# Decoder trunk on one core: branch C's first gated row and sample state moved ahead of the decays, two slab splits moved earlier

### What does this kernel compute?

```python
# branch C, prompt, in chunks; branch C, sample, one step:
diff = where(tri, bcum[:, :, None] - bcum[:, None, :], -inf)
A = sum(qi[:, :, None] * ki[:, None] * exp(diff), axis=-1)
o = einsum('btsh,bshv->bthv', A, vi) + einsum('bthk,bhkv->bthv', qi * exp(bcum), S)
...
S = exp(ft)[..., None] * S + kt[..., :, None] * vt[..., None, :]
o = einsum('bhk,bhkv->bhv', qt, S)
# the merge of the branches:
mix = (gates[:, :, 0] * (h_a @ w_pa) + gates[:, :, 1] * (h_b @ w_pb) + gates[:, :, 2] * (h_c @ w_pc))
```

### What does the change do?

In VectorE's list the split for `P00` is asked for after the queries are spread, and `gated(0)` and `sample_state(0)` stand ahead of the decays and differences of their stage; the split for `P06` stands ahead of the last gate of branch A. ScalarE's list follows: the split for `P00` ahead of the sample's high part, the decay of the sample state ahead of two exponentials, the split for `P06` ahead of the last gate. TensorE's list is the same.

```diff
@@ VectorE @@
                     if n == 0:
                         sample_output()
                         spread_queries()
+                        weights(si["P00"])
+                    if n == 1:
+                        gated(0)
+                        sample_state(0)
                     for i in (2 * n + 4, 2 * n + 5):
                         decayed(i)
                         if i + 3 < 16:
                             difference(i + 3)
-                    if n == 1:
-                        gated(0)
-                        sample_state(0)
-                    elif n == 2:
+                    if n == 2:
                         weights(si["g02"])
                         gate(0, 2)
...
                 for e in range(2):
                     head_low(1, e, ys[e])
+                weights(si["P06"])
                 gate(0, 7)
-                weights(si["P06"])
                 gated(6)
                 gated(7)
@@ ScalarE @@
                         gate(0, 1)
+                        weights(si["P00"])
                         hi("ysm", [(brh[0][:, :, TP:T], ysm[:, :, :])], ["free oh"])
                         sample_keys(0)
+                        decayed_state(0)
                     for i in (2 * n + 7, 2 * n + 8):
                         if i < 18:
                             decays(i)
-                    if n == 0:
-                        decayed_state(0)
-                    elif n == 2:
+                    if n == 2:
                         sample_keys(1)
                         decayed_state(1)
                         gate(0, 2)
...
                 weights(si["g07"])
                 head_high(1)
+                weights(si["P06"])
                 gate(0, 7)
-                weights(si["P06"])
                 weights(si["P07"])
```

### Where does the old version spend its time?

One profiled execution on the slowest core, in us unless ns is written; L12 is line 12 of the kernel. 1 busy time (PEld: TensorE's weight loads), 2 busy tenths in 40 slices (PEclk: granted clock), 3 DMA queues, 4 the chain that ended last, 5 costly groups with the idle time before them and its releaser, 6 DMA issues.

```text
span 2133.1 us, 50029 instructions
## 1 busy us (share of the span) xinstructions
PE 2060.5 (97%) x21100; PEld 1945.8 (91%) x21100; DVE 1037.9 (49%) x1602; ACT 720.0 (34%) x1135; POOL 298.1 (14%) x534
## 2 busy tenths in 40 slices
PE   8999999999999999999999999899899999999998
PEld 8888878789999999999998888787799999999998
DVE  6766423256756544443367654133656564444333
ACT  4453214155433322222235431142553332222221
POOL 0103445520000000000001034445100000000000
PEclk9999999999999999999999999999999999999999
DMA  6226899963333333333332378989523333333332
GB/s 215 81 60 208 290 325 309 327 215 87 108 102 91 91 95 92 90 95 89 95 132 84 102 250 295 309 289 327 186 64 124 100 90 91 93 95 89 92 92 75
DMA packets 165558, 322.45 MB, mean 151 GB/s; under 512 B 24419, under 2 KB 104854, under 8 KB 164822
## 3 DMA queue, kind: packets, MB, share of 16 engines
q10 hardware_dynamic: 46944, 147.87, 23.0%
q1 hardware_dynamic: 93814, 100.04, 14.4%
q0 software_dynamic: 24576, 71.34, 9.9%
HBM read 307.08 MB, written 12.08 MB: 150 GB/s over the span
## 4 chain that ended last, share of the span: by engine, by line
PE 78%; DVE 9%; DMA 5%; issue 3%; ACT 3%; SPq 1%; ACTq 0%; POOLq 0%; POOL 0%; DVEq 0%
PE PS L1772 23%; PE PS L1774 22%; PE PS L1773 22%; DMA kpg<-in_cache_keys 3%; DMA vpg<-in_cache_vals 2%; PE PS L2019 2%; DVE wl L682 2%; PE PS L2049 2%; PE PS L1825 1%; PE PS L2024 1%; PE PS L1811 1%; ACT P L1442 1%; DVE P L847 1%; ACT wh L1341 1%; DVE PTl L689 1%
## 5 line engine op out<-in xcount | busy, mean ns | idle before, releaser
L1772 PE MATMUL PS<-hh,wh 128*128 128x260 f32 x3008 | 870.0, 289 | 9.1 <-DVE wl L682 6.5
L1774 PE MATMUL PS<-hl,wh 128*128 128x260 f32 x3008 | 857.1, 285 | 0.0
L1773 PE MATMUL PS<-hh,wl 128*128 128x260 f32 x3008 | 856.3, 285 | 0.0
L1772 PEld LDWEIGHTS PS<-hh,wh 128*128 128x128 f32 x3008 | 574.5, 191 | 25.4 <-issue 14.0
L1774 PEld LDWEIGHTS PS<-hl,wh 128*128 128x128 f32 x3008 | 574.4, 191 | 0.0
L1773 PEld LDWEIGHTS PS<-hh,wl 128*128 128x128 f32 x3008 | 574.0, 191 | 0.2
L682 DVE TENSOR_TENSOR wl<-raw,wh 128x1024 fp32r<-128x1024 f32 (+4 forms) x326 | 359.4, 1103 | 317.2 <-ACT wh L1341 316.6
L1341 ACT ACTIVATE wh<-raw 128x1024 fp32r<-128x1024 f32 (+4 forms) x326 | 304.9, 937 | 459.3 <-PE PS L1774 456.0
L1772 PE MATMUL PS<-fh,wh 128*128 128x260 f32 x704 | 199.4, 283 | 0.0
L1774 PE MATMUL PS<-fl,wh 128*128 128x260 f32 x704 | 198.8, 282 | 0.0
L1773 PE MATMUL PS<-fh,wl 128*128 128x260 f32 x704 | 198.7, 282 | 0.0
(11 more groups left out here) (344 smaller groups left out, 2995.6 us busy)
## 6 DMA issues: line engine op xcount, KB each, us to landing
raw<-in_wpack ACTq DMA_DIRECT2D x238, 512.0 KB, 3.6
kpg<-in_cache_keys SPq DMA_DIRECT2D x256, 144.0 KB, 4.3
vpg<-in_cache_vals SPq DMA_DIRECT2D x256, 128.0 KB, 5.5
vpg<-in_cache_vals POOLq DMA_DIRECT2D x256, 128.0 KB, 5.4
kpg<-in_cache_keys POOLq DMA_DIRECT2D x208, 144.0 KB, 3.9
raw<-in_wpack ACTq DMA_DIRECT2D x48, 256.0 KB, 3.3
raw<-in_wpack ACTq DMA_DIRECT2D x16, 384.0 KB, 3.2
kx_most<-in_cache_keys POOLq DMA_DIRECT2D x42, 144.0 KB, 3.6
```

The costliest lines, as they stand in the source:

```text
L1772: pe.matmul(out, w[0], x[0], start=first, stop=False)
L1773: pe.matmul(out, w[1], x[0], start=False, stop=False)
L1774: return pe.matmul(out, w[0], x[1], start=False, stop=last)
```

### How long did it take before?

| what | before |
|---|---|
| median of 3 runs | 2141.02 us (2132.51 to 2141.05) |
| profiled execution, own time | 2134.73 us |
| its span, mean granted clock | 2133.1 us, 0.983 |
| PE busy | 2060.5 us (97%) |
| PE weight loads busy (overlap PE) | 1945.8 us (91%) |
| DVE busy | 1037.9 us (49%) |
| ACT busy | 720.0 us (34%) |
| chain that ended last | PE 78%, DVE 9%, DMA 5%, issue 3%, ACT 3% |

### What happened to the run time?

Run time stayed within half a per cent, down by 0.33%.

| what | before | after |
|---|---|---|
| median | 2131.82 us (14 runs, 2126.75 to 2141.05) | 2125.06 us (14 runs, 2118.90 to 2132.99) |
| ratio to before | 1 | 0.9967, 95% interval 0.9954 to 0.9981 |
| profiled execution, own time | 2134.73 us | 2132.99 us |
| its span, mean granted clock | 2133.1 us, 0.983 | 2131.3 us, 0.983 |
| PE / DVE / ACT busy | 2060.5 / 1037.9 / 720.0 us | 2058.7 / 1038.5 / 720.6 us |

The kernel before was run again beside the changed one, so its median is now over 14 runs and not the one of the first three. The gain is 0.33% of 2131.82, 7.0 us.

What follows compares the result with a forecast made beforehand. TensorE was taken to bound the kernel where the change acts. Removed idle of 9.2 us, 3.4 us of low clock behind the slab waits and 2 us from a shortened low stretch made some 14 us: 2127 us, range 2116 to 2136.

Steps and rivals of the forecast that it cites:

- The slab split at the last gate: Branch C's first gate slab, split right after the head rows: 1.8 us idle and about 1.7 us low clock go per layer.
- The waits for VectorE at the first gated row and the sample state: Branch C's second pair and the gate projection behind it: waits of 1.5 + 1.1 and 1.9 + 1.1 us go.
- That this removed idle time is gained time: Both layers: all 9.2 us of removed idle, slab waits included, lie on TensorE's path and count as gain.
- The low clock of stage 1: Around the first two waits: the low stretch begins before TensorE idles, so it stays, shortened by only 2 us.
- The way to the other side: Second row's and state's stage: pushed decays and exponentials come late, TensorE waits, clock falls, 2146 us; slower by over 0.5% 0.03.

### Why was the prediction half right?

The prediction named 2127 us within 2116 to 2136 us; 2125.06 us was measured. That the time fell into the range is partly luck. It was worked out as some 14 us off a median of 2141 us (its terms add to 14.6), and with more runs the kernel before stands at 2131.82 us. The gain is 7.0 us (ratio 0.9967, 0.9954 to 0.9981): half of the forecast, and within 0.5%, where the larger chance was put on more than 0.5%.

The main cause of the measured gain is one moved line on each of VectorE and ScalarE, ahead of branch A's last gate: the split of branch C's first gate slab, for which TensorE waited 1.8 us per layer. With it alone the kernel took 2126.18 us, ratio 0.9961 (0.9946 to 0.9976), as much as the whole change within the measurement.

Two stages are told apart here, in each of the two layers. Stage 1 runs from VectorE's masking of the diagonal blocks to the gated row ahead of branch A's last gate, and holds the reordered gated row and sample state. Stage 2 runs from there to the second mixed row of branch C, and holds the slab split.

- **The slab split at the last gate: right in mechanism and size.** Forecast were 1.77 us of wait and about 1.7 us for the low clock behind it per layer, 3.5 us. Measured were 3.55 and 3.58 us (stage 2 from 32.70 and 32.73 to 29.15 us), with the low clock going from 3.4 us to none. In the traces with the old order, of the kernel before and of the one with the gated row and state alone, the 3.4 us of low clock stood behind the 1.8 us wait in all four layers; in the three traces with the new order it stood in none of the six.
- **The waits for VectorE at the first gated row and the sample state: removed, as forecast.** 1.5 + 1.1 us in one layer and 1.9 + 1.1 us in the other are gone from the waits. The decays pushed behind them did come in time: the waits view names no wait for a decayed row.
- **That this removed idle time is gained time: the step that failed.** The sum took 5.6 us for it, and 2 us for less low clock. Stage 1 gave 1.08 us in the first layer and lost 0.13 us in the second, 0.95 us in place of 7.6. Of the 5.6 us, 3.1 us came back at the next meeting: the second state update waited 2.2 and 0.9 us until ScalarE had read the first sample output, whose result space it takes over. Another 1.0 us came back as short gaps without a releaser (1.3 and 1.5 us in the two layers against 1.1 and 0.7), and TensorE was busy 0.5 us longer. The prediction had no term for ScalarE's read. It stood behind a decay of state, a table load and a sigmoid, 33.3 us after the stage's start in the first layer both before and after; in the second layer it even came later, at 35.7 in place of 33.9 us, since VectorE held back the decay differences while it waited for the first gated row. With that read moved ahead of the decay and the sigmoid its wait went in both layers, a wait of 1.1 us stood at the gate behind it, stage 1 took 94.82 and 97.38 us, and the kernel's ratio to before was 0.9947 (0.9926 to 0.9968). How much of this is the removed wait and how much a lucky low clock (0.0 us of it in the first layer) stays open.
- **The low clock of stage 1: the term was wrong.** Forecast was one stretch made shorter, for 2 us in all. Measured were 10.2 and 10.2 us of low clock before, 6.8 and 13.6 us after: the same sum. That it does not begin with TensorE's waits was seen rightly: the second layer had it without any wait for another engine ahead of it. The new wait had low clock behind it in both layers, but the kernel before had 3.4 us of it shortly behind the same update in its first layer, without that wait, so its share is not shown.
- **The way to the other side** was that the pushed decays and the exponentials behind them come late at the second row and state, TensorE waits there instead, the clock falls again, and the kernel takes 2146 us. Half of this happened. TensorE did wait at the second state's update, for a result space; in the second layer that result space came free late because the exponentials ahead of its read did. It cost the first part's gain and hardly more: with the gated row and state alone the kernel took 2130.54 us, ratio 0.9989 (0.9971 to 1.0008), where the forecast 7.6 us would be 0.9964.

That the first part gained next to nothing rests on the medians: 0.9989 with it alone, and 0.9967 with it against 0.9961 without it where the slab split was moved. The profiled executions agree with each other on the result, but not on the way: with the gated row and state alone the new wait was only 0.6 and 0.7 us, TensorE's idle time in stage 1 fell by 4.2 us, and its busy time rose by 3.8 us with 13.7 and 13.6 us of low clock. Which of the two, the new wait or the low clock, takes the larger share in a typical run is open, since the low clock of stage 1 changes from execution to execution: with unchanged lists there the second layer's stage took 98.72 us once and 96.66 us another time.

### What carries over to other kernels?

When a wait of the engine that sets the pace is taken away, that engine comes sooner to all its later meetings: for each of them look up, in the list of every other engine, how far ahead of it that engine stands, the readers that only free a result space included. Here a read of 0.16 us had 2.2 us to spare in the first layer before (it ended at 496.17 us, and the update began at 498.40 us). The removed waits alone, 2.6 us, would have used that up; TensorE came 4.4 us sooner, since the low clock ahead of the update was gone too, and waited 2.2 us. Look also at what the moved work itself must wait for: VectorE stood 1.79 us at the gated row in the second layer, and all work behind it came later. A slab split, or another small operation on which the pacing engine waits, belongs ahead of scalings and sigmoids whose results are wanted later. And two profiled executions may differ by more outside a change than within it, so compare them from mark to mark.

### What did the runs show of the hardware?

TensorE's clock was at half its full level (1.2 in place of 2.4 GHz) after a wait of only 1.8 us between long dense stretches: in four of four layers with that wait, and in none of the six without it. In the windows at low clock 11 to 13 matmuls of 260 columns stood in 2 us, in place of 18 or 19. The Trainium skill (TensorE: Matmul & The Clock Gate, section "The HAM clock gate") has these two levels and says that a clock gate sets them by how busy the array has been; the traces agree on the two levels and on about half the pace (a matmul of 260 columns started every 0.22 us in place of 0.12 us). Without the wait TensorE was idle 1.8 us less and busy 1.8 us less from the gated row to branch C's second mixed row. So the wait cost 3.5 us here, twice its own length.

In the stage of the score blocks, where blocks of 32 columns alternate with dense projections, the low clock came with no wait for another engine just ahead of it too. In these windows of the changed kernel's second layer, ahead of its wait for ScalarE's read, only gaps of under 1 us stand before and in the low stretch:

```profile
1528.00:1530.00 2.00, 1.77 (x31) 1.73 (x31) 0.45 (x1) 0.58 (x2) 0.00 (x0) 1.00 0.46 131
1530.00:1532.00 2.00, 1.86 (x97) 1.48 (x97) 1.16 (x8) 1.08 (x4) 0.00 (x0) 0.67 0.04 8
1532.00:1534.00 2.00, 1.33 (x41) 1.26 (x41) 1.94 (x6) 2.00 (x8) 0.00 (x0) 0.50 0.00 0
1534.00:1536.00 2.00, 2.00 (x11) 2.00 (x10) 1.94 (x6) 2.00 (x8) 0.00 (x0) 0.50 0.04 8
```

Its amount per layer was between 0.0 and 13.7 us over the five traces, for lists that differ little. In this stage TensorE was busy 91.7 us with none of it and 96.4 to 97.2 us with 13.6 or 13.7 us. That alone can move one execution by some us, as much as the whole change gained. A wait did not always bring it either: in the kernel with the read moved ahead both layers had a wait of 1.1 us at the same place; around it one layer had 6.8 us of low clock and the other none.
